# The MLP's first pair of token tiles stores four weight sums instead of seven blocks; the second pair loads the plain blocks itself

### What does this kernel compute?

```python
def channel_mlp(h, w1, w2):
    return jnp.square(jax.nn.relu(h @ w1)) @ w2      # 1024 -> 4096 -> 1024

def reference(x, ...):
    for i in range(4):                               # DEPTH
        h = rmsnorm(x, norm_mix[i])
        x = x + mixer(h)                             # i % 3: 0 gMLP, 1 pooling, 2 Conformer conv
        x = x + channel_mlp(rmsnorm(x, norm_mlp[i]), m_w1[i], m_w2[i])
    return rmsnorm(x, norm_final)
```

### What does the change do?

Pair 0 stores only the four sums of a unit (columns 2048 to 4096, 512 KB). Pair 1 loads those four with SyncE, and the three plain quadrants that it uses (columns 512 to 2048) with GpSimd from the float32 weights, with the cast. The model's latency for weight loads of the MLP and for the `m_pre` transfers becomes 5 us instead of 2 us, which lays the engines' orders out anew. At the MLP behind the Conformer mixer, the scaling of tiles 0 and 1 all goes to ACT, the sum of squares of tile 1 to POOL, and half of the later normalisation to POOL and ACT. The final store yields between its four parts, so that they can be interleaved.

```diff
--- before.py
+++ after.py
@@ -175,7 +175,7 @@
 
 class Op:
     __slots__ = ("i", "eng", "fns", "deps", "cost", "dma", "nbytes", "banks", "table", "users", "left",
-                 "ready", "start", "end", "pos", "val", "know", "tag", "port")
+                 "ready", "start", "end", "pos", "val", "know", "tag", "port", "lat")
 
 
 class Sched:
@@ -195,11 +195,12 @@
         self.dma_keys.append(name)
         return name
 
-    def op(self, eng, fns, rd=(), wr=(), cost=0.1, dma=None, nbytes=0, table=None, after=(), tag="", port=False):
+    def op(self, eng, fns, rd=(), wr=(), cost=0.1, dma=None, nbytes=0, table=None, after=(), tag="", port=False, lat=None):
         if not isinstance(fns, (list, tuple)):
             fns = [fns]
         o = Op()
         o.i, o.eng, o.fns, o.cost, o.dma, o.nbytes, o.table, o.tag = len(self.ops), eng, fns, cost, dma, nbytes, table, tag
+        o.lat = self.DMA_LAT if lat is None else lat
         o.port = port or (eng == "pool" and dma is None)
         deps = set(after)
         banks = []
@@ -315,7 +316,7 @@
             if o.dma is not None:
                 st = max(s + cost, dma_free)
                 dma_free = st + o.nbytes / self.DMA_RATE
-                o.end = dma_free + self.DMA_LAT
+                o.end = dma_free + o.lat
             else:
                 o.end = s + cost + (0.12 if e == "pe" else 0.06)
             order[e].append(i)
@@ -533,7 +534,7 @@
         return place(name, shape, dt, X_OFF + 3 * 4 * S + off, nres)[:2]
 
     if layers:
-        m_pre = nc.dram_tensor("m_pre", [2, 16, 128, 3584], BF16, kind="Internal").ap()
+        m_pre = nc.dram_tensor("m_pre", [2, 16, 128, 2048], BF16, kind="Internal").ap()
         pre_r = [[Res() for _ in range(16)] for _ in range(2)]
         st_key = [sc.dma_key(f"st{i}") for i in range(NSLOT)]
         pre_key = [sc.dma_key(f"pre{i}") for i in range(NSLOT)]
@@ -711,6 +712,7 @@
 
 
     H_BLK = 4
+    LOAD_LAT = 5.0
     RELIEF = ("A11", "A12")
     POOL_OFF = 32 * KB
     POOL_N = 53
@@ -748,7 +750,7 @@
                 h[tt] = mix_h4(tt)
                 hT, hr = h[tt]
                 for kc in range(KC):
-                    scale_x(kc, tt, gcol, hT[:, kc, :], [hr[kc]], "dve" if kc % 2 else "act")
+                    scale_x(kc, tt, gcol, hT[:, kc, :], [hr[kc]], "act")
                 rst[tt] = rms(tt, None, mode)
                 yield
                 hn[tt] = mix_h4(tt + 2)
@@ -775,15 +777,17 @@
         def load_raw(name, idx):
             t, r, key = take_slot()
             last_load[0] = sc.op("pool", I("dma_start", out=t[:, 0:2048], in_=dram[name][l, idx], max_dma_last_dim=8192), wr=[r],
-                                 cost=0.95, dma=key, nbytes=512 * 2048, tag="load")
+                                 cost=0.95, dma=key, nbytes=512 * 2048, tag="load", lat=LOAD_LAT)
             w_ops.append(last_load[0])
             return (t,) + views(t, r)
 
         def load_pre(kind, idx):
-            t, r, _ = take_slot()
-            sc.op("sp", I("dma_start", out=t[:, 512:4096], in_=m_pre[kind, idx]), rd=[pre_r[kind][idx]], wr=[r],
-                  cost=0.06, dma=pre_key[slot_of(t)], nbytes=256 * 3584, tag="pre")
+            t, r, key = take_slot()
             v, vr = views(t, r)
+            sc.op("pool", I("dma_start", out=t[:, 512:2048], in_=dram["m_w%d" % (kind + 1)][l, idx, :, 512:2048], max_dma_last_dim=8192),
+                  wr=[vr[k] for k in QUADS[1:4]], cost=0.95, dma=key, nbytes=512 * 1536, tag="load", lat=LOAD_LAT)
+            sc.op("sp", I("dma_start", out=t[:, 2048:4096], in_=m_pre[kind, idx]), rd=[pre_r[kind][idx]], wr=[vr[k] for k in QUADS[4:]],
+                  cost=0.06, dma=pre_key[slot_of(t)], nbytes=256 * 2048, tag="pre", lat=LOAD_LAT)
             return four(v), vr
 
         def wsums(t, v, vr):
@@ -795,8 +799,8 @@
 
         def keep(kind, idx, t, vr):
             if not (last and kind and idx >= 12):
-                sc.op("sp", I("dma_start", out=m_pre[kind, idx], in_=t[:, 512:4096]), rd=[vr[k] for k in QUADS[1:]],
-                      wr=[pre_r[kind][idx]], cost=0.06, dma=st_key[slot_of(t)], nbytes=256 * 3584, tag="keep")
+                sc.op("sp", I("dma_start", out=m_pre[kind, idx], in_=t[:, 2048:4096]), rd=[vr[k] for k in QUADS[4:]],
+                      wr=[pre_r[kind][idx]], cost=0.06, dma=st_key[slot_of(t)], nbytes=256 * 2048, tag="keep", lat=LOAD_LAT)
 
         def square(bk, p, b, i, k):
             a, ar = A[(p, b, i, k)] = tile()
@@ -959,9 +963,9 @@
                                   rd=[wr_[wk]] + [r for _, r in ts], wr=[bk], cost=c_pe(4, p1 - p0), tag="W2")
                         add_to_x(dc, tt, bk, cs)
                     while ends:
-                        ends.pop()()
+                        run_all(ends.pop()())
                     ends.append(nxt(tt, cs) if t else nxt(tt))
-            ends.pop()()
+            run_all(ends.pop()())
 
         ends = []
         work = []
@@ -974,10 +978,10 @@
         def gen_store(tt):
             end = nxt(tt)
             yield
-            end()
+            yield from end()
 
         hold = []
-        early = [prep(tt, "dve" if raw_first else "pool") for tt in range(2)]
+        early = [prep(tt, "dve" if raw_first and tt == 0 else "pool") for tt in range(2)]
         yield early, hold
         for e in early:
             run_all(e)
@@ -986,7 +990,19 @@
             G1(0, 0, i)
             sums(0, 0, i)
         for tt in hn:
-            rmsnorm(tt, gcol, *hn[tt], rs=rst[tt])
+            hT, hr = hn[tt]
+            rs, rs_r = rst[tt]
+            for kc in range(KC):
+                if kc % 2:
+                    t, t_r = next_sq()[::2]
+                    sc.op("pool", I("tensor_tensor", out=t[:], in0=xs(kc, tt), in1=rs, op=ALU.mult), rd=[xr(kc, tt), rs_r], wr=[t_r],
+                          cost=c_pool(), port=True, tag="xrs")
+                    sc.op("act", I("activation", out=hT[:, kc, :], in_=t[:], func=AF.Copy, scale=pv[:, gcol + kc:gcol + kc + 1]),
+                          rd=[t_r, pv_res], wr=[hr[kc]], cost=c_act(), tag="xg")
+                else:
+                    sc.op("dve", I("scalar_tensor_tensor", out=hT[:, kc, :], in0=xs(kc, tt), scalar=pv[:, gcol + kc:gcol + kc + 1],
+                                   in1=rs, op0=ALU.mult, op1=ALU.mult), rd=[xr(kc, tt), rs_r, pv_res], wr=[hr[kc]], cost=c_dve(),
+                          port=True, tag="hT")
         for j, (p, b) in enumerate(pipe):
             more = j + 1 < len(pipe)
             plain = last and not more
@@ -1859,6 +1875,7 @@
                               cost=c_dve(n), port=True, tag="fin")
                 sc.op("sp", I("dma_start", out=out_d[tt, :, k0:k0 + k, cs], in_=x_), rd=rr, cost=0.06, dma="out", nbytes=128 * 4 * k * n,
                       tag="out")
+                yield
         return end
 
     mixers = []
@@ -1871,7 +1888,7 @@
         run_all(chan)
     if not layers:
         for tt in range(NT):
-            store(tt)()
+            run_all(store(tt)())
     sc.schedule()
     with nc.Block() as block:
         sc.emit(block, banks)
```

### What does the profiler show before the change?

The page is one execution under the profiler, slowest core; times in us unless marked ns, Lnnn a source line. Parts: engine busy times, 40 slices in busy tenths (PEclk is TensorE's granted clock), DMA queues, the critical chain, the costliest instruction groups (busy, mean ns, idle before and its releaser), DMA issues.

```text
span 3141.4 us, 46858 instructions; the slowest of 8 cores (3123.6 to 3141.4 us)
## 1 busy us (share of the span) xinstructions
PE 3018.5 (96%) x15001; PEld 1443.2 (46%) x15290; DVE 2262.7 (72%) x3798; ACT 1305.3 (42%) x2277; POOL 597.5 (19%) x633
## 2 busy tenths in 40 slices
PE   8999999999999999999999899999999999999998
PEld 4444444444444444444585344444444444444444
DVE  7945756677779977777467877877755758577886
ACT  4312433433645253456534523553322333433555
POOL 1111323000204230010651400102212142200200
PEclk9999999999999999999999999999999999999999
DMA  9699997986448279754422597547898998986553
GB/s 166 105 160 164 163 165 130 211 205 183 161 152 140 48 197 218 210 200 143 104 36 87 141 227 191 189 153 154 142 165 131 153 144 139 204 202 164 165 179 103
DMA packets 119729, 494.20 MB, mean 157 GB/s; under 512 B 10048, under 2 KB 13248, under 8 KB 119488
## 3 DMA queue, kind: packets, MB, share of 16 engines
q0 software_dynamic: 66592, 233.60, 46.9%
q1 hardware_dynamic: 52896, 257.58, 24.4%
HBM read 597.31 MB, written 127.40 MB: 231 GB/s over the span
## 4 chain that ended last, share of the span: by engine, by line
PE 83%; DMA 8%; DVE 4%; issue 3%; ACT 1%; POOL 0%; DVEq 0%; SPq 0%; ACTq 0%; POOLq 0%
PE bank L164 83%; DMA ring<-m_w 6%; DVE xT L164 1%; DMA xT<-x 1%; DMA m_pre<-ring 1%; DVE m_tv L164 1%; DVE ring L164 0%; DMA ring<-b_w_out 0%; ACT sq L164 0%; DVE mh1v L164 0%; DVE bank L164 0%; DMA ring<-a_w_in 0%; ACT m_tv L164 0%; DVE rs L164 0%; DVE mh3v L164 0%
## 5 line engine op out<-in xcount | busy, mean ns | idle before, releaser
L164 DVE TENSOR_TENSOR xT<-bank,xT 128x512 f32<-128x512 f32 (+2 forms) x972 | 704.9, 745 | 286.2 <-PE bank L164 269.3
L164 PE MATMUL bank<-m_tv,ring 128*128 128x512 bf16 (+2 forms) x3657 | 825.3, 377 | 56.2 <-DVE xT L164 46.5
L164 PEld LDWEIGHTS bank<-m_tv,ring 128*128 128x128 bf16 x3724 | 361.1, 99 | 488.5 <-issue 89.1
L164 ACT ACTIVATE bank<-bank 128x512 f32<-128x512 f32 x496 | 289.2, 586 | 499.3 <-PE bank L164 406.5
L164 ACT ACTIVATE m_tv<-bank 128x512 bf16<-128x512 f32 x511 | 302.0, 598 | 41.0 <-DVE bank L164 5.6
L164 DVE TENSOR_TENSOR ring<-ring 128x512 bf16<-128x512 bf16 (+1 forms) x384 | 196.5, 529 | 168.0 <-DMA ring<-m_w 160.9
L164 POOL TENSOR_TENSOR sacc<-sacc,sq 128x512 f32<-128x512 f32 (+1 forms) x156 | 211.3, 1354 | 255.1 <-ACT sq L164 218.0
L164 DVE TENSOR_TENSOR m_tv<-m_tv,m_tv 128x512 bf16<-128x512 bf16 x494 | 216.5, 469 | 53.1 <-ACT m_tv L164 50.1
L164 POOL DMA_DIRECT2D ring<-m_w x132 | 71.1, 539 | 914.1 <-PE bank L164 804.8
L164 ACT ACTIVATE sq<-xT 128x512 f32<-128x512 f32 (+1 forms) x252 | 152.0, 621 | 144.5 <-POOL sacc L164 85.6
L164 PE MATMUL bank<-m_hv,ring 128*128 128x512 bf16 x688 | 172.4, 379 | 3.6 <-DVE xT L164 1.9
(11 more groups left out here) (240 smaller groups left out, 4101.9 us busy)
## 6 DMA issues: line engine op xcount, KB each, us to landing
m_pre<-ring SPq DMA_DIRECT2D x124, 896.0 KB, 9.0
ring<-m_pre SPq DMA_DIRECT2D x124, 896.0 KB, 5.1
ring<-a_w_in POOLq DMA_DIRECT2D x88, 1024.0 KB, 14.7
ring<-m_w POOLq DMA_DIRECT2D x132, 512.0 KB, 8.4
ring<-a_w_out POOLq DMA_DIRECT2D x64, 768.0 KB, 8.8
xT<-x SPq DMA_DIRECT2D x16, 512.0 KB, 12.2
ring<-b_w_in POOLq DMA_DIRECT2D x8, 1024.0 KB, 15.1
out<-xT SPq DMA_DIRECT2D x12, 512.0 KB, 3.8
```

The lines of the kernel that those rows point to most:

```text
L164: return lambda e: getattr(e, _method)(*[_r(a) for a in args], **{k: _r(v) for k, v in kwargs.items()})
```

### How long did it take before?

| | before |
|---|---|
| time, median of 3 | 3148.75 us (3141.12 to 3447.19) |
| profiled execution: its own time | 3143.02 us |
| profiled execution: span of the slowest core | 3141.4 us (cores: 3123.6 to 3141.4) |
| PE busy | 3018.5 us, 96% of the span |
| DVE busy | 2262.7 us, 72% |
| ACT, POOL busy | 1305.3 us, 597.5 us |
| HBM read, written | 597.31 MB, 127.40 MB |
| m_pre stores | 124 of 896 KB, median 9.0 us from issue to landing |
| m_pre loads | 124 of 896 KB, median 5.1 us |
| m_w loads (KB as written in bf16) | 132 of 512 KB, median 8.4 us |

### Faster or slower?

The kernel now needs 1.3% less time.

The changed kernel takes 3102.6 us (median of 4, 3102.09 to 3104.06) against 3144.93 us for the kernel before beside it (median of 4: 3140.44 to 3148.75, and one of 3447.19): ratio 0.9871, 95% interval 0.9851 to 0.989, so 1.3% faster, some 41 us. The forecast was 3110 us.

A forecast was written before the change was run, and what follows sets the result against it. TensorE was taken to bound the kernel, busy 3018.5 of 3141.4 us, leaving some 123 us of gaps. Winning back 32 us of waits and 3 us more gave 3145 - 35 = 3110 us, range 3085 to 3140.

The forecast's parts named there:

- the sum had 35 for everything: Whole kernel: 32 us of TensorE's waits for additions plus 3 us from other reorderings and steadier clock, matmul work unchanged.
- The gaps come from order: VectorE waits 160.9 us for weight loads before the sums; additions freeing PSUM banks stand behind, costing TensorE 48.4 us.
- mostly in pair 0: Some 123 us of TensorE gaps sit mostly in pair 0 of each MLP, where 100 us lose 7.6 us.
- The change acts on both links: Pair-0 DMA per unit falls from 6.0 to 4.9 us, so loads land earlier; the later model latency puts sums behind additions.
- two thirds of TensorE's 48.4 us of waits for the additions: The share of TensorE's waits for the additions into xT expected back: 32 us.
- Loads keep ahead: Pair 1: a unit's DMA rises from 2.7 to 4.1 us, under its matmuls' 6 us; DMA share about 0.65.
- the way to a slower kernel that the prediction named: Pair 1's GpSimd loads reach TensorE late, 2 us at each of 62 unit pairs: some 3234 us; slower by over 2%: 0.04.
- 3 us from the other reorderings and a steadier clock: Gain of 3 us outside the additions' waits, from the other reorderings and steadier clock.

### Why was the prediction right, and where its sum was off?

The kernel went from 3144.93 to 3102.6 us, against a forecast of 3110 us with a range of 3085 to 3140. The main cause is what the prediction named: in pair 0 of each MLP, VectorE's queue held the sums of a weight unit ahead of the additions that free PSUM banks, and the sums waited for loads. VectorE's wait for loads fell from 160.9 to 0.6 us and TensorE's wait for the additions from 48.4 to 8.5 us; the four pair-0 stages went from 811.4 to 756.9 us. That the total came so near is in part luck: pair 0 brought 54.5 us where the sum had 35 for everything, and pair 1 and the rest of the program took 13.9 us back, which the sum had at nothing.

- **"The gaps come from order": the sums stand ahead of the additions, and TensorE waits behind both.** Shown. With nothing but the model's latency of the weight loads and `m_pre` transfers raised from 2 to 5 us, all bytes as before and loads as late as before (8.5 us from issue to landing), the kernel took 3100.58 us, ratio 0.9876: all of the gain. VectorE's wait for loads was 22.0 us there, TensorE's for the additions 6.4 us. Loads that go out earlier are not the reason: counted from the first product of the first layer's MLP, the first ten loads are issued at the same times in both kernels. The prediction also put the gaps "mostly in pair 0"; it was about half of them, 53.6 of some 101 us of waits that the trace lists for TensorE, and 9.4 us are left there.
- **"The change acts on both links": order and traffic.** Right, but the prediction did not see that one link is enough. With every engine's order as before and only pair 0's stores cut from 896 to 512 KB, the kernel took 3109.57 us (ratio 0.9894). Both remove the same wait, so their gains do not add: pair 0 became 42.0 us shorter by the latency alone, 36.4 us by the small stores alone, and 54.5 us by the whole change, small edits included (the work moved off VectorE behind the Conformer mixer, and the final store in four parts). And they have to fit: with the large stores put back under the new order the kernel took 3123.6 us, with the latency put back to 2 us beside the new data path 3123.66 us.
- **The sum: two thirds of TensorE's 48.4 us of waits for the additions, 32 us.** Mis-sized. Those waits fell by 39.9 us (82%); in the four pair-0 stages, where 41.0 us of them lay, none is left. With them went 3 us of other waits there and some 10 us more, for which the likely reason, not measured by itself, is the granted clock (in the first layer's 600 to 700 us it went from 0.97 to 1.00). So pair 0 fell by 54.5 us.
- **"Loads keep ahead" in pair 1, with a DMA share of about 0.65.** Failed in one place. The DMA share came out as worked out (0.62 to 0.70), but a mean share says nothing of a burst. In the second layer two stores of 1,280 KB go out on SyncE's queue just ahead of pair 1's loads; with cast loads now beside them, those loads landed after 25 and 29 us, and TensorE stood still for 10.6 us. With the clock lost behind it, the stage grew by 15.0 us. Moving the two stores apart brought it back to 224.0 us and the kernel to 3090.15 us. The kernel before had the same two stores and lost nothing there: its loads behind them landed within 16 us. Cast loads and stores have to meet for it, and at the wrong moment: with the latency put back to 2 us, cast loads and the same stores left the stage at 224.7 us. This is a small case of the way to a slower kernel that the prediction named (late loads in pair 1), though by the queue of SyncE, not by GpSimd's.
- **3 us from the other reorderings and a steadier clock.** Probably more: without the small edits one execution took 3110.58 us, 8 us longer. That size stays open.

So the change wins by its engine orders. Its new data path adds nothing beside them as it stands: the latency alone gives 3100.58 us, the whole change 3102.6 us. In pair 0 the whole change is 12.5 us better than the latency alone (756.9 against 769.4 us), 8.1 of them in the third layer, behind the Conformer mixer, where the small edits act; pair 1 gives back 15.0 us (923.3 against 908.3 us), 13.9 of them in the second layer. The whole change without the small edits differs from the latency alone by the data path only, and its one execution took 3110.58 us: as it stands the data path seems to cost about 10 us, near to what the two stores cost, and the small edits to win 8 us back. These sizes are not settled, since the kernel before took 3152.4 us beside the one run and 3140.8 us beside the other.

On the loads behind the stores: the Trainium skill, page "DMA: Bandwidth & Descriptors", section "Queues, rings and completion order", says that a DMA engine consumes the descriptors of one queue in the order of its ring and takes turns between the queues that have work. The trace agrees: on SyncE's queue the loads behind 2,560 KB of stores took 25 and 29 us, while GpSimd's loads of the same microseconds took 11 and 14.

### What carries over to other kernels?

Where engines run in a fixed order laid out by a model, look first at whether the model's landing times are those of the trace: one constant was worth as much as a new data path. Here a load alone landed 6.2 us after its issue in the model (0.95 us to issue it, 3.2 us for its 1.05 MB of float32 at the model's 325 GB/s, and the 2 us), against a median of 8.4 us and a longest of 16.1 us in the trace; with 5 us it lands after 9.2 us. When two edits take away the same wait, run each alone before adding their gains. And when traffic moves from one stage to another, look for bursts in the new stage, large stores ahead of urgent loads on one queue, and not only at the mean share of the DMA engines.

### What did the runs show of the hardware?

- Loads that cast float32 to bf16 took the DMA engines about as long per MB of float32 read as the other queue's bf16 transfers took per MB. From before to after, the software queue went from 46.9% of 3141.4 us for 233.60 MB to 56.1% of 3100.8 us for 282.36 MB, so 266 us more for 48.8 MB written, 5.5 us per MB of bf16, or 2.7 us per MB of float32 read; the hardware queue shed 289 us for 97.5 MB, 3.0 us per MB. Storing and loading four blocks in place of seven, and casting three again, left the time of the two queues about as it was (2240 us before, 2217 us after, of all 16 engines).
- This idle stretch cost more than its length. Behind the 10.6 us wait the products came at half speed for some microseconds, as the windows of the changed kernel from 1341 us on show (the last three columns are the granted clock, the DMA share and GB/s):

```profile
1341.00:1352.00 11.00, 0.42 (x2) 0.14 (x2) 0.86 (x2) 3.74 (x8) 3.08 (x3) 0.63 1.02 226
1352.00:1360.00 8.00, 7.92 (x25) 2.89 (x24) 2.41 (x4) 2.12 (x4) 1.26 (x1) 0.65 0.33 125
1360.00:1370.00 10.00, 9.92 (x46) 4.24 (x45) 8.24 (x14) 3.95 (x7) 2.42 (x3) 1.00 0.55 145
```

In the 8 us behind it 25 products ran, where at full clock 37 would have (46 in 10 us): some 2.6 us lost at the lower of the two levels (1.2 GHz against 2.4 GHz), on top of the wait.
